# The V gather of a slot moved from two slots behind to right behind its U gather

**Profile.** The page is one execution under the profiler, slowest core; times in us unless marked ns, Lnnn a source line. Parts: engine busy times, 40 slices in busy tenths (PEclk is TensorE's granted clock), DMA queues, the critical chain, the costliest instruction groups (busy, mean ns, idle before and its releaser), DMA issues.

```text
span 3304.7 us, 37677 instructions
## 1 busy us (share of the span) xinstructions
PE 2685.9 (81%) x12028; PEld 1799.6 (54%) x12028; DVE 2130.0 (64%) x4057; ACT 909.0 (28%) x3572; POOL 1387.0 (42%) x1158
## 2 busy tenths in 40 slices
PE   7498998775588779969699999889999998957542
PEld 1198997664344457634365565556565555535520
DVE  0365586774355401127888897778798878875867
ACT  0133100222132210012144443434353434330110
POOL 0011232110000000005777777677687776764555
PEclk9699999887677779989899999999999999976556
DMA  7332576433201023238998999798999898979878
GB/s 250 112 95 77 153 216 183 109 91 89 62 23 34 12 78 101 103 144 309 391 384 319 365 345 370 287 370 307 360 349 385 303 395 296 385 277 397 307 261 305
DMA packets 377866, 776.57 MB, mean 235 GB/s; under 512 B 46248, under 2 KB 185513, under 8 KB 377612
## 3 DMA queue, kind: packets, MB, share of 16 engines
q0 software_dynamic: 154144, 562.17, 45.6%
q1 hardware_dynamic: 201128, 181.32, 17.6%
q10 hardware_dynamic: 22404, 30.78, 3.0%
HBM read 744.79 MB, written 29.58 MB: 234 GB/s over the span
## 4 chain that ended last, share of the span: by engine, by line
PE 24%; issue 11%; DVE 7%; DMA 5%; another core or an unknown queue 4%; POOL 3%; ACT 2%; SPq 1%; POOLq 0%; DVEq 0%; ACTq 0%
PE mix_pair L1792 15%; DMA mix_u<-in_peer_u,mix_ids 3%; DVE mix_acc L2112 2%; DVE mix_u L2207 2%; PE mix_pair L1807 2%; POOL mix_v L1734 2%; PE mix_pair L1901 2%; POOL mix_u L1725 1%; PE mix_pair L1760 1%; DMA smp_w_out<-in_peer_keys 1%; PE mix_pair L1776 1%; PE mix_pair L1872 1%; ACT mix_pair L1972 1%; PE mix_pair L1794 1%
## 5 line engine op out<-in xcount | busy, mean ns | idle before, releaser
L1792 PE MATMUL mix_pair<-pag_wx,pag_ckvT 128*128 128x384 f32 (+3 forms) x3072 | 985.4, 468 | 40.2 <-issue 19.4
L1734 POOL DMA_INDIRECT mix_v<-in_peer_v,mix_ids x512 | 655.3, 1280 | 286.9 <-issue 172.5
L1792 PEld LDWEIGHTS mix_pair<-pag_wx,pag_ckvT 128*128 128x128 f32 x3072 | 573.6, 194 | 341.6 <-issue 69.0
L2207 DVE CUSTOM_DVE_ANT_0 mix_u<-mix_u,mix_h 128x1024 f32<-128x1024 f32 x512 | 622.5, 1216 | 199.4 <-DMA mix_u<-in_peer_u,mix_ids 172.2
L1725 POOL DMA_INDIRECT mix_u<-in_peer_u,mix_ids x512 | 581.5, 1136 | 284.3 <-issue 152.0
L2112 DVE SCALAR_TENSOR_TENSOR mix_acc<-mix_v,mix_coef,mix_acc 128x1024 f32<-128x1024 f32 x449 | 574.5, 1280 | 0.0
L1972 ACT ACTIVATE mix_pair<-mix_pair 128x128 f32<-128x128 f32 x1024 | 268.9, 263 | 486.9 <-PE mix_pair L1792 274.3
L1807 PE MATMUL mix_pair<-mix_v,mix_diag 128*128 128x512 f32 x236 | 135.8, 705 | 106.0 <-ACT mix_diag L1989 104.8
L1972 ACT ACTIVATION_READ_ACCUMULATOR mix_pair<-mix_pair 128x1 f32 x1024 | 191.2, 187 | 0.0
L2267 POOL MEMSET sqr_mask<- 8x64 f32 x1 | 0.1, 141 | 437.0 <-POOLq L462 437.0
L313 PE MATMUL stp_ps<-inp_h_hi,stp_w_hi 128*128 128x260 f32 x512 | 148.3, 290 | 17.9 <-DVE stp_w_lo L307 17.9
(11 more groups left out here) (461 smaller groups left out, 4665.2 us busy)
## 6 DMA issues: line engine op xcount, KB each, us to landing
pag_ckv<-in_cache_ckv SPq DMA_DIRECT2D x128, 256.0 KB
ada_w<-in_w_ada SPq DMA_DIRECT2D x12, 2048.0 KB, 7.8
stp_w<-in_w_in SPq DMA_DIRECT2D x32, 512.0 KB
cnv_w<-in_w_in SPq DMA_DIRECT2D x26, 512.0 KB, 3.7
keep_proj<-stp_out ACTq DMA_DIRECT2D x32, 260.0 KB
stp_st<-in_state_ssm POOLq DMA_DIRECT2D x8, 1024.0 KB, 7.2
out_ssm_s<-stp_st POOLq DMA_DIRECT2D x8, 1024.0 KB
scn_w<-in_w_in SPq DMA_DIRECT2D x16, 512.0 KB, 7.0
```

The source lines that it names most:

```text
L1734: pool.indirect_dma_start(v[:, y % VR, :], None, v_rows, bass.IndirectOffsetOnAxis(at, 0)).then_inc(v_in[y % VR], 16)
L1792: last = pe.matmul(to, ckvT[:, g % 2, k, :], wx[:, k, lo:hi], start=(k == 0), stop=(k == KL - 1))
L2207: dve.tensor_tensor_reduce(u[:, r, :], u[:, r, :], h2[:, t % 2, :], 1.0, 0.0, ALU.mult, ALU.add, dots[:, t % 2, slot:slot + 1]).then_inc(u ...
```

**Starting point.**

- time, median of 3 runs: 3285.78 us (3259.08 to 3290.75)
- profiled execution, its own time: 3306.44 us
- its span in the profile: 3304.7 us
- granted TensorE clock, mean: 0.868 of full speed
- TensorE, VectorE, ScalarE, GpSimd busy: 81%, 64%, 28%, 42% of the span
- moved: 776.57 MB, 562.17 MB of it by GpSimd's queue

**Computes.**

```python
ids = jnp.take_along_axis(cid, j, axis=-1)          # 8 heads x 16 picks a token
g = jax.nn.softmax(top_s, axis=-1)
act = jax.nn.gelu(jnp.einsum('thkd,td->thk', u_tab[ids], hb), approximate=False)
return jnp.einsum('thk,thkd->td', g * act, v_tab[ids])
```

**Modification.**

`BEHIND` is the number of slots by which the V gather follows the U gather in GpSimd's program.

```diff
 UR, VR, NPG = 4, 8, 24
-LAG, BEHIND = 6, 2
+LAG, BEHIND = 6, 0
```

**Effect.** Slower: a run takes 8.8% more time than it did.

The changed kernel takes 3567.42 us (median of 10 runs, 3560.81 to 3573.10) against 3280.41 us for the kernel before in the same comparison (median of 10, 3259.08 to 3313.93). The ratio is 1.0883, with a 95% interval from 1.0848 to 1.0917: slower by 287 us.

A forecast was written before the change was run, and what follows sets the result against it. In the expert stage no single engine had much slack; a gather loop of 3.65 us a step, 0.2 us over before, meant 110 us for 512 slots, net 95. Predicted 3380 us, 8 in 10 between 3285 and 3490 us.

The forecast's parts named there:

- four U buffers would work like three: U ring in the gather stage: a slot's U buffer was free one step before its gather could be issued; no separate size.
- 95 us forecast: Expert stage: net time added, from 0.2 us a slot or 110 us for 512 slots, less what TensorE-bound slots hide.
- The step is then ... 3.65 us, 0.2 us over now: Expert stage: the new loop gives 3.65 us a slot, against 3.43 us a slot before.
- (3.4 + 3.9) / 2: Gather loop: issues of 3.4 us plus a landing of 3.9 us, shared by two steps, giving 3.65 us a step.
- the landing: U(x+1) arriving, with the V gather and a page ahead of it: 3.2 to 4.8 us, middle 3.9.
- two steps: Gather loop: the steps said to run while V(x) and U(x+1) are issued and U(x+1) lands.
- The 3.4 us for the issues: GpSimd: V(x) and U(x+1) as 0.30 + 0.95 + 0.30 + 0.95 us, and 0.9 us more where one meets a dot.
- the other one: The forecast's loop of issues and landing alone; with V's wait one step later, 7.3 us a step, over 5200 us.
- 15 us off for slots in which TensorE bounds the step: Expert stage: such slots hide part of the loop, so 110 us becomes net 95 us.
- GpSimd's wait for TensorE's rows: Every eighth V row is freed by TensorE, 78.6 us waited before; U would feel it too, nothing added.
- called nearly full: GpSimd in the expert stage: only 0.30 us between gather issues, and a U issue of 1.83 us where it met a dot.
- the way it was to stay at 3285 us: Other side: gathers in flight keep the DMA engines full at 0.96, so nothing changes; within 1% had chance 0.22.

**Why the forecast was right in kind and too small.**

**The main cause.** GpSimd issues its gathers in program order. With V right behind U, the V issue of slot x waits for a buffer that VectorE frees with its accumulation in step x-2, and not in step x-4 as before, and the next U gather stands behind that wait although its own buffer is free. So a circle of VectorE's dot with a U row, its accumulation of a V row, V issue, U issue and landing of the U rows, 10.97 us long, has to fit into three steps (a step runs from the start of one slot's dot to that of the next), where the median step before was 2.98 us. The median step became 3.58 us. What shows it: with the old order, but the V ring cut from 8 to 6 buffers so that V waited for step x-2 all the same, the kernel took 3555.77 us; with the new order, but one buffer moved from the U ring to the V ring, which puts V's wait at step x-3 and the next U gather behind a dot, 3342.70 us; the kernel before took 3313.81 us on that chip. In the main comparison the changed kernel took 3567.42 us against 3280.41.

**Right.** The forecast named this wait, said that four U buffers would work like three (with three the changed kernel took 3560.67 us, with four 3567.42), and that the time would grow.

**Wrong: the size, 95 us forecast and 287 us measured.** The step that failed is the comparison "The step is then ... 3.65 us, 0.2 us over now". The new step was put at 3.65 us, and the median measured is 3.58. But "now" was the mean of all slots, 3.43 us, in which long stalls are spread out: in the kernel before, 26 of 511 steps took over 6 us, and what they took above the median sums to 177 us, 0.35 us a slot. The loop competes with the usual step, and that was 2.98 us: 0.60 us were lost on it, not 0.22. Most of the stalls did not go away in return; 27 steps were over 6 us afterwards, with 130 us above the median. Mean against mean, the step went from 3.42 to 3.93 us and not to 3.65: 0.51 us a slot, 261 us over the 511 steps.

**Right by luck: the 3.65 us.** It came from (3.4 + 3.9) / 2, the two issues and the landing, while "two steps" run. That leaves VectorE's own dot and accumulation (2.43 us) out of the circle, and counts two steps where the circle spans three. The closed form is (2.43 + 3.4 + 3.9) / 3 = 3.24 us, which alone would have promised no loss against 3.43. What brought it back up is a second error, the landing: 4.99 us and not 3.9. The 3.4 us for the issues held as a sum, 3.48 measured, but not in its parts: from the end of an accumulation to the issue that waits for it 0.81 us passed, not the 0.30 us seen between two issues that wait for nothing, while meeting dots cost both issues together 0.47 us on average, not 0.9. With V's wait put off by one step more (the V ring cut from 8 to 7), where the two forms part, the kernel took 4285.71 us; the closed form had said 4250 to 4500, the other one over 5200.

The Trainium skill ("DMA: Bandwidth & Descriptors", section "Anatomy of one DMA — SWDGE (gpsimd) path") fits one transfer from this queue as 2.0 us plus its bytes over 436 GB/s; for 512 KB that is 3.2 us, an estimate from that page. The trace differs: the U gather, with a V gather issued just ahead of it, came 4.99 us after its issue had ended, and still 4.60 us with the V ring cut to 7, where the DMA engines were least busy, so the measured figures stand in the sum.

**Wrong in small things.** The forecast took 15 us off for slots in which TensorE bounds the step. No run separates such slots, so whether TensorE hid any of the loss stays open; its share of the chain that ended last fell from 24% to 4% of the span. GpSimd's wait for TensorE's rows, feared to grow, fell from 78.6 to 55.6 us. GpSimd, called nearly full, was busy for 149 of 200 us in the stretch before. The forecast also said that V would in practice go out no earlier. Against its own slot it did, at the median 4.2 us ahead of the slot's dot where it was 0.6 us, but that was worth nothing: in neither trace does an accumulation wait for a V gather.

**Wrong: the way it was to stay at 3285 us.** Full DMA engines would have covered the shorter lead. They fell from 0.96 to 0.88 busy and from 360 to 311 GB/s in the same stretch: a share of 0.96 was not a backlog that the loop could live on.

**What to carry to other kernels.**

On an engine that issues in order, the latest wait in the sequence sets the lead of everything behind it: write each wait as the step whose end it needs, and close the loop with the consumer's own work in it, its length divided by the number of steps that it spans. Compare that with the median step, not with a mean that carries stalls, most of which stay. The median overstates a small loss, though: with V one slot behind U, and with one buffer moved from U to V, it rose by 0.14 and 0.23 us, and the mean by 0.09 us in both. When a wait has to come earlier, the buffer belongs to the ring whose wait binds: in the changed kernel one buffer moved from U to V brought 3342.70 us, 0.6% over before, while the same buffer taken out of the U ring altogether cost nothing (3560.67 us).

**What the runs showed of the hardware.**

GpSimd's gather issue took 0.95 us (median of 216) when it met neither a dot nor an accumulation. When it met one, it mattered which began first. Of 297 issues that began inside a dot with over 0.3 us of it left, 282 ended 0.80 to 0.84 us after the dot, so that an issue took up to 2.0 us; 14 of the other 15 began within 0.05 us of the dot's own start and took 0.95 us. Of 300 issues that began before a dot, 288 took under 1.0 us, and the dots that began inside an issue took 1.226 us (median), like the others. All these are from the timeline of the kernel after. The accumulation holds an issue up as the dot does; in the kernel after few issues begin inside one, but with one buffer moved from the U ring to the V ring 34 began inside an accumulation, with over 0.3 us of it left and no dot beside them, and 33 of these ended 0.80 to 0.84 us after it. One of them:

```profile
1540.42 1.28 DVE L2112 SCALAR_TENSOR_TENSOR mix_acc<-mix_v,mix_coef,mix_acc 128x1024 f32<-128x1024 f32 x1
```

```profile
1541.31 1.21 POOL L1725 DMA_INDIRECT mix_u<-in_peer_u,mix_ids  x1 [3.21 <-DVE mix_dots L2207]
```

The accumulation ends at 1541.70, the issue at 1542.52. The Trainium skill ("SBUF — State Buffer", section "SBUF: two separate sides") says that a VectorE instruction with two SBUF inputs and a GpSimd operation that reads SBUF lock a shared port pair against each other, and that the one that starts first holds it for the whole of its instruction. Both the dot and the accumulation read two tiles in SBUF, and the gather reads its row numbers there; the trace agrees for issues that begin inside either. It does not show the other direction, since dots began inside running issues and took no longer.

A landing of a 512 KB gather shrank little when the DMA engines were less busy: it came 4.99 us after the issue's end in the changed kernel (0.88 busy in the stretch from 1900 to 2100 us), and 4.60 us with the V ring cut from 8 to 7 buffers (0.67 busy).
